# Up projection of a convolutional FFN as seven quarter products instead of eight, with sums on Pool, in smaller groups

### What does this kernel compute?

```python
D_MODEL, D_FF, SEQ, DEC_SEQ, CONV_W = 1024, 2816, 1024, 64, 3
def conv_ffn(x, prev_u, g_ffn, w_up, conv_w, conv_b, w_down):
    T = x.shape[1]
    u = rms_norm(x, g_ffn) @ w_up                     # 1024 -> 2 * 2816
    up = jnp.concatenate([prev_u, u], axis=1)
    c = conv_w[0] * up[:, :T] + conv_w[1] * up[:, 1:T + 1] + conv_w[2] * up[:, 2:T + 2] + conv_b
    a, b = jnp.split(c, 2, axis=-1)
    out = (jax.nn.silu(a) * b) @ w_down               # 2816 -> 1024
    return x + out, up[:, -(CONV_W - 1):]
```

### Which lines change?

Pairs 0 and 1 stay as they are. From pair 2 on the up projection is treated as a product of 2 x 2 quarters (the blocks `a` and `b`, two halves of the 1024 inputs, two halves of 544 frames) and is done by seven products of sums instead of eight products, Winograd's form of Strassen's algorithm. Each of the seven is 2 banks x 4 blocks x 3 passes = 24 matmuls of 272 columns. The sums of frames are made once, during the plain pairs (ACT scales, Pool subtracts, both halves are split off); the sums of weights are made on Pool for every pair; the results are summed by the evictions on VectorE and by adds on Pool, which also multiplies by `rstd4`. The scale of a pair's weights comes from a sum of squares (two ACT passes) instead of a maximum (VectorE). Taps, SiLU and gate product of a pair come during the next pair, or, for the last pair of a group, after it. Pool takes the low half of the gated products, and the groups are 4, 4, 4, 4, 3, 3, with weights of the down projection in tiles of their own (`wd`). Constants' semaphores are merged.

```diff
-GROUPS = [8, 7, 7]
+GROUPS = [4, 4, 4, 4, 3, 3]
+PLAIN = 2
+QUAD = 272
+HALF = 2 * QUAD
...
     @block.gpsimd
+        def weight_sums(q, stage):
+            for h in range(2):
+                pool.wait_ge(S[f"w3_s{h}"], stage * 16 + (64 + 16 * 9))
+            low, high = wraw3[0], wraw3[1]
+            pool.tensor_tensor(s_raw[1][:], low[:, 0:4, :], low[:, 4:8, :], ALU.add).then_inc(S["ss_d"], 1)
+            pool.tensor_tensor(s_raw[2][:], low[:, 0:4, :], high[:, 0:4, :], ALU.subtract).then_inc(S["ss_d"], 1)
...
+            def low_g(slot, f):
+                pool.wait_ge(S["gh_d"], f + 1)
+                for a, b, c in ((0, T_P, 0), (T_P, T, T_P + 2)):
+                    r = pool.tensor_tensor(gsp[1][:, slot, a:b], ct[1][:, c:c + b - a], gsp[0][:, slot, a:b].bitcast(F32),
+                                           ALU.subtract)
+                r.then_inc(S["gl_free"], 1)
+            def pair_sums(i, more):
+                q = i + q0
+                if more:
+                    pool.wait_ge(S["sl_d"], q * 7 + 7)
+                    weight_sums(q + 1, i + (stage0 + 1))
+                if not (isinstance(i, int) and i == 0):
+                    low_g(i + (n_plain - 1), i + (q0 + PLAIN - 1))
...
+                pool.tensor_tensor(ub[0][:, 2 + HALF:2 + T_P], u_three[:, 0:whole], p_five[:, 0:whole], ALU.add)
+                pool.tensor_tensor(ub[0][:, T_P + 4:TU], u_three[:, whole:HALF], p_five[:, whole:HALF], ALU.add
+                                   ).then_inc(S["sr_d"], 1)
+                pool.wait_ge(S["sr_d"], q * 7 + 1)
+                normalize(0, 1)
+                pool.wait_ge(S["sa_d"], q * 6 + 6)
+                pool.tensor_tensor(ub[0][:, 2:2 + HALF], u_three[:], p_four[:], ALU.add).then_inc(S["sr_d"], 1)
+                pool.wait_ge(S["sr_d"], q * 7 + 3)
+                normalize(0, 0)
+                pool.tensor_tensor(u_two[:], u_two[:], p_five[:], ALU.add).then_inc(S["sr_d"], 1)
+                pool.wait_ge(S["sv_d"], q * 8 + 6)
+                normalize(1, 0)
+                pool.wait_ge(S["sv_d"], q * 8 + 8)
+                normalize(1, 1)
...
     @block.tensor
+        def product(q, o, bank, free):
+            pe.wait_ge(S["sl_d"], q * 7 + (o + 1))
+            for c in range(2):
+                free(c)
+                for k in range(4):
+                    for x3, (a, b) in enumerate(PASSES):
+                        r = mm(bank[c][:, 0:QUAD], sp7[o][a][:, k, :], operand(o, b, k, c), k == 0 and x3 == 0,
+                               k == 3 and x3 == 2)
+                r.then_inc(S["st_f"], 1)
...
+            product(q, 0, banks_x, plain_done if begins and gi == 0 else free_after("sv_d", q * 8 + (3 - 8)))
+            if begins and gi == 0:
+                pe.wait_ge(S["tq_l"], 12)
+            product(q, 1, banks_y, down_done if begins else free_after("sv_d", q * 8 + (7 - 8)))
+            product(q, 2, banks_z, down_done if begins else free_after("sv_d", q * 8 + (5 - 8)))
+            if more:
+                pe.wait_ge(S["fp_d"], q + (6 + 1))
+                mm(psT[:, 2:3], ones_b[:], peak_b[:, 3:4], True, True).then_inc(S["fp_f"], 1)
+            product(q, 3, banks_x, free_after("sa_d", q * 6 + 1))
...
             pe.wait_ge(S["gl_free"], f0)
-            pe.wait_ge(S["up_free"], 6 * f0 + 6)
+            pe.wait_ge(S["sv_d"], 8 * q0)
+            pe.wait_ge(S["sa_d"], 6 * q0)
...
     @block.scalar
+            def seven(i, prev, follows):
+                q, f = i + q0, i + ff
+                act.wait_ge(S["fi_d"], f + 1)
+                if prev:
+                    seven_high(q, 6)
...
+                keep(q, 0, p_one, (psS[:, 0:512], psS[:, 512:1024]), "sv_d", q * 8 + (6 - 8))
+                if prev:
+                    act.wait_ge(S["sr_d"], q * 7)
+                    first_tap(1, f - 1)
+                    silu(f - 1)
+                for h in range(2):
+                    take_state(h, f)
+                if follows == "up":
+                    square_sums(q + 1, i + (stage + 1))
+                if prev:
+                    high_g(i + (n_plain - 1), f - 1)
+                keep(q, 2, p_five, (psO, psS[:, 1024:1536]), "sr_d", q * 7 + (5 - 7))
+                if follows == "up":
+                    for o in range(4):
+                        seven_high(q + 1, o)
...
     @block.vector
+            def seven(i, prev, follows):
+                q, f = i + q0, i + ff
+                if prev:
+                    two_taps(0, f - 1)
+                    seven_low(q, 6)
+                    two_taps(1, f - 1)
...
+                evict(q, 1, banks, p_one, whole(u_two, 0))
+                if prev:
+                    gate_product(f - 1)
+                if follows == "up":
+                    add_squares(q + 1)
+                    root_scale(q + 1)
+                    for o in range(2):
+                        seven_low(q + 1, o)
...
+                dve.wait_ge(S["sr_d"], q * 7 + 5)
+                evict(q, 6, banks, u_two, late_half)
...
+            two_taps(0, f0 - 1)
+            two_taps(1, f0 - 1)
+            gate_product(f0 - 1)
```

More of the change, by code:

```diff
@@ L727, in _ @@
             pool.dma_start(x_in[fb % 2][:], x_scr[fb]).then_inc(S[f"ld_xi{fb % 2}"], 16)
+        for k in range(4):
+            pool.wait_ge(S["tb_d"], k + 1)
+            one, three, two = t_work
+            pool.tensor_tensor(one, three, one, ALU.subtract).then_inc(S["tp_d"], 1)
+            pool.wait_ge(S["tp_d"], 4 * k + 1)
+            pool.tensor_tensor(three, three, two, ALU.subtract).then_inc(S["tp_d"], 1)
+            pool.wait_ge(S["tp_d"], 4 * k + 2)
+            pool.tensor_tensor(two, two, one, ALU.subtract).then_inc(S["tp_d"], 1)
+            pool.wait_ge(S["tp_d"], 4 * k + 3)
+            pool.tensor_tensor(t_last[:, k, :], t_last[:, k, :], two, ALU.subtract).then_inc(S["tp_d"], 1)
@@ new lines, in _ @@
+        pe.wait_ge(S["w3l"], 2 * KB + 1)
+        pe.wait_ge(S["up_free"], 6)
+        for k in range(KB):
+            pe.wait_ge(S["x2l"], k + 1)
+            for c, (c0, m) in enumerate(CHUNKS):
+                r = split_product(ring_u[c][:, 0:m], w_f[0], x2s, range(KB), slice(c0, c0 + m), 3 * k, 3 * k + 3)
+                if k == KB - 1:
+                    r.then_inc(S["up_f"], 1)
+            if k == 4:
+                sums4(KB - 1)
+        pe.wait_ge(S["sqrt4"], 3)
+        spread_peaks(psT[:, 0:1], 0, 4)
@@ L1100, in _ @@
+        up(0, 1, True)
+        up(1, 0, False)
+        up(1, 1, False)
+        q0, f0 = 0, 0
+        for gi, ng in enumerate(GROUPS):
+            n = ng - (PLAIN if gi == 0 else 0)
+            seven(0, q0, gi, n > 1)
+            if n > 2:
+                with pe.Fori(1, n - 1) as i:
+                    seven(i, q0, gi, True)
+            if n > 1:
+                seven(n - 1, q0, gi, False)
+            q0 += n
             f0 += ng
-            blk += 2 * ng
+            blk = PLAIN_BLOCKS + 8 * gi
@@ new lines, in take_state, with first_tap @@
+        def take_state(h, f):
+            act.wait_ge(S["u_free"], f * 2 + (h + 1))
+            copy(ub[h][:, T_P + 2:T_P + 4], state[:, f + FB * h, :]).then_inc(S["state_d"], 1)
+            act.wait_ge(S["state_d"], f * 2 + (h + 1))
+        def first_tap(h, f):
+            act.wait_ge(S["gl_free"], f + 1)
+            b = f + FB * h
+            act.activation(ct[h][:], ub[h][:, 2:TU], ACT.Identity, scale=taps[2][:, bass.ds(b, 1)],
+                           bias=cbias[:, bass.ds(b, 1)]).then_inc(S["ct_a"], 1)
@@ new lines, in silu, with high_g, square_sums @@
+        def silu(f):
+            act.wait_ge(S["u_free"], f * 2 + 3)
+            act.activation(ct[0][:], ct[0][:], ACT.Silu).then_inc(S["silu_d"], 1)
+        def high_g(slot, f):
+            act.wait_ge(S["gm_d"], f + 1)
+            copy(gsp[0][:, slot, 0:T_P], ct[1][:, 0:T_P])
+            copy(gsp[0][:, slot, T_P:T], ct[1][:, T_P + 2:TU - 2]).then_inc(S["gh_d"], 1)
+        def square_sums(q, stage):
+            for h in (1, 0):
+                act.wait_ge(S[f"w3_s{h}"], stage * 16 + (64 + 16 * 9))
+                wait(act, "wq_d", q * 2 + (1 - h))
+                act.activation(squares[:], wraw3[h][:].rearrange("p k c -> p (k c)"), ACT.Square,
+                               accum_out=w_sum[:, h:h + 1]).then_inc(S["wq_d"], 1)
@@ new lines, in t_high @@
+        def t_high(k):
+            act.wait_ge(S["tp_d"], 4 * k + 4)
+            copy(tt[0][0][:, k, :], t_work[0])
+            copy(tt[2][0][:, k, :], t_work[1])
+            copy(tt[1][0][:, k, :], t_work[2]).then_inc(S["tq_h"], 1)
+        act.activation(w_sum[:, 0:1], eps_t, ACT.Silu)
+        for f in range(PLAIN):
+            for h in range(2):
+                take_state(h, f)
+                if h == 0:
+                    t_values(2 * f)
+                act.wait_ge(S["up_free"], 6 * f + 3 * h + 9)
+                first_tap(h, f)
+                if f == 0:
+                    act.wait_ge(S[f"w3_s{h}"], 64 + 16 * 10)
```

(64 more changed lines are left out.)

567 lines of the change are left out of this document (346 added, 221 removed).

### What did one profiled run look like?

The page is one execution under the profiler, slowest core; times in us unless marked ns, Lnnn a source line. Parts: engine busy times, 40 slices in busy tenths (PEclk is TensorE's granted clock), DMA queues, the critical chain, the costliest instruction groups (busy, mean ns, idle before and its releaser), DMA issues.

```text
span 1900.3 us, 31172 instructions
## 1 busy us (share of the span) xinstructions
PE 1776.8 (94%) x12029; PEld 1311.1 (69%) x12029; DVE 1134.2 (60%) x2345; ACT 777.2 (41%) x1326; POOL 104.4 (5%) x176
## 2 busy tenths in 40 slices
PE   5989999999999999986999989999999999999997
PEld 3556666666666565655999966668976679766797
DVE  6465656656475757667553487774257753477621
ACT  5546555565555655656212244441013321132311
POOL 3110101010010000000000000000000000000011
PEclk9989999999999999997999999999999999999999
DMA  6250607051313132212342201111111111111121
GB/s 189 85 162 15 182 1 195 1 137 60 93 59 92 59 82 69 56 62 80 106 136 93 80 23 56 44 55 45 44 45 44 44 49 40 45 52 47 42 86 47
DMA packets 151098, 137.93 MB, mean 73 GB/s; under 512 B 7800, under 2 KB 133858, under 8 KB 150992
## 3 DMA queue, kind: packets, MB, share of 16 engines
q1 hardware_dynamic: 134176, 78.29, 15.2%
q0 software_dynamic: 16816, 58.18, 9.6%
HBM read 109.24 MB, written 27.21 MB: 72 GB/s over the span
## 4 chain that ended last, share of the span: by engine, by line
PE 76%; DVE 8%; ACT 6%; issue 5%; DMA 4%; POOL 1%; DVEq 0%; SPq 0%; ACTq 0%; POOLq 0%
PE bank L747 42%; PE psS L747 16%; PE psO L747 11%; PE psT L963 2%; DMA cum_s<-c_scr 2%; DMA gate<-gate_scr 1%; ACT sc L1384 1%; DVE sc L1873 1%; PE psT L747 1%; ACT pT_h L1152 1%; DVE peak_w L1615 1%; PE bank L775 1%; DMA x_tm<-in_x_prompt 1%; DVE m_a L1980 0%; ACT k_tm L1152 0%
## 5 line engine op out<-in xcount | busy, mean ns | idle before, releaser
L747 PE MATMUL bank<-xn_hi,w_h 128*128 128x364 f16 (+1 forms) x984 | 315.8, 321 | 7.6 <-DVE xn_lo L1602 2.4
L747 PE MATMUL bank<-xn_lo,w_h 128*128 128x364 f16 (+1 forms) x984 | 315.2, 320 | 0.0
L747 PE MATMUL bank<-xn_hi,w_l 128*128 128x364 f16 (+1 forms) x984 | 314.9, 320 | 0.0
L747 PE MATMUL psS<-x_h,wf_l 128*128 128x364 f16 (+1 forms) x528 | 167.5, 317 | 0.0
L747 PE MATMUL psS<-x_h,wf_h 128*128 128x364 f16 (+1 forms) x528 | 167.5, 317 | 0.0
L747 PE MATMUL psS<-x_l,wf_h 128*128 128x364 f16 (+1 forms) x528 | 167.5, 317 | 0.0
L1520 ACT ACTIVATE ct<-u,vecs 128x1090 f32<-128x1090 f32 x44 | 57.1, 1297 | 259.0 <-DVE u L2097 233.4
L747 PEld LDWEIGHTS bank<-xn_hi,w_h 128*128 128x128 f16 x984 | 97.1, 99 | 70.8 <-issue 9.6
L747 PEld LDWEIGHTS bank<-xn_hi,w_l 128*128 128x128 f16 x984 | 97.1, 99 | 56.6 <-issue 1.8
L747 PEld LDWEIGHTS bank<-xn_lo,w_h 128*128 128x128 f16 x984 | 97.2, 99 | 49.5 <-issue 1.5
L1602 DVE SCALAR_TENSOR_TENSOR pT_l<-psT,pT_h 128x1024 f16<-128x1024 f32 (+8 forms) x72 | 54.4, 756 | 117.9 <-ACT pT_h L1152 117.7
(11 more groups left out here) (371 smaller groups left out, 4197.3 us busy)
## 6 DMA issues: line engine op xcount, KB each, us to landing
wraw<-in_w_up SPq DMA_DIRECT2D x44, 512.0 KB, 3.9
wraw<-in_w_in SPq DMA_DIRECT2D x41, 512.0 KB, 7.7
gate<-gate_scr POOLq DMA_DIRECT2D x16, 544.0 KB, 4.5
wraw<-in_w_down SPq DMA_DIRECT2D x16, 448.0 KB, 3.8
cum_s<-c_scr POOLq DMA_DIRECT2D x8, 544.0 KB, 8.5
x_scr<-xT POOLq DMA_DIRECT2D x8, 544.0 KB, 7.7
sqq<-rt_scr SPq DMA_DIRECT2D x16, 272.0 KB, 4.3
sqk<-rt_scr SPq DMA_DIRECT2D x16, 272.0 KB, 5.5
```

What stands on the lines that cost most here:

```text
L747: return pe.matmul(out, w, x, start=first, stop=last, **kw)
```

### How long did it take before?

| | |
|---|---|
| runs, median of 3 | 1902.83 us (1901.15 to 1903.01) |
| profiled execution, span | 1900.3 us (its own time; no other is kept for it) |
| TensorE matmul busy | 1776.8 us (94%), 12029 matmuls |
| VectorE busy | 1134.2 us (60%) |
| ACT busy | 777.2 us (41%) |
| Pool busy | 104.4 us (5%) |
| chain that ended last | PE 76%, DVE 8%, ACT 6%, issue 5%, DMA 4%, POOL 1% |
| waits of PE, 1340 to 1900 us, longest entries | 5.8 us (the final transposes), 2.7 us, 1.7 us |

### What was expected?

TensorE was taken to bound the FFN. From 1902.8 us, minus 56 saved, plus 46 (group ends), 19 (squares), 17 (down to up) and 13 (first pair) gave 1942 us; predicted 1940 us, 1908 to 1970, slower 0.84.

### Faster or slower?

New time over old: 1.0934, so slower.

The changed kernel takes 2078.22 us (median of 4, 2077.69 to 2078.94) where the kernel before took 1901.99 us in the same comparison (4 runs, 1898.81 to 1903.01): the ratio is 1.0934, with a 95% interval from 1.0916 to 1.0952. It is 176 us slower; 1940 us was forecast, with 1970 us as the upper bound.

What follows compares the result with a forecast made beforehand.

Steps and rivals of the forecast that it cites:

- Pool's price: Low half on Pool at a group's end: estimated 1.1 to 2.5 us, from an iota of the same width at 1.05 us.
- Middle pairs: Inside a group, TensorE waits before the fourth product for the sums of squares: 2.4 us in eight pairs, 19 us.
- Group ends: Last product's 11.5 us chain, covered by few down matmuls: six ends at 6.4 to 7.8 us, 0.9 us for banks; 46 us.
- First pair of seven: It waits 13 us for its scale, weights and token sums, made after the last plain eviction.
- From down back to up: Both weight blocks and two squares must come within one down step: 3.5 us, five times, 17 us.
- The gain: Up projection: 168 matmuls of 272 columns at 0.113 us make 19.0 us against 21.8 us a pair; twenty pairs save 56 us.
- The way to the other side: Ends cost only 4 us each and squares come in time: 1884 us; faster was given 0.12.

### Why was the prediction wrong?

The direction was right and the size was not: 38 us slower was forecast and 176 us was measured. The main cause is that the change puts about 20 us of two-input Pool instructions beside VectorE in every pair. Pool and VectorE hold each other up, and the pair then lasts as long as a loop through both queues and not as long as the matmuls. This is shown from both sides. With Pool's instructions cut to 8 columns from the second group on, the changed kernel took 1994.8 us instead of 2078.2, 83 of the 176 us, and a group of four pairs took 146.8 us instead of 164.0. The kernel before with small groups went from 1953.6 to 2044.1 us by 12 adds a pair on Pool that nobody waited for. The rest of the loss is the smaller groups (52 us) and the start of the seven products in the first group (44 us, where Pool was not cut and how much of it is Pool's stays open).

Point by point:

- **The step that failed: Pool's price.** The prediction took Pool from an iota, 1.1 to 2.5 us for a tile of 1088 columns, put it only into the chain at a group's end, and counted VectorE's work by rows in which Pool did nothing ("VectorE worked 76 us of those 100, so each pair has some 5 us of slack"). The low half took 2.35 us for its 1024 prompt columns and stayed in that range. But Pool's instructions together are busy 20.5 us in a pair of 26.9 us, and VectorE's splits of 512 columns grew from 0.75 us to 0.92 and 1.11 us on average, a four-column copy up to 1.27 us. VectorE was busy 21.4 to 22.0 us in a middle pair, where 168 matmuls need 19.4 us, and 16.5 us with Pool cut: the slack was gone.
- **Middle pairs, 19 us forecast.** The wait for the sum of squares was named rightly, but sized with undisturbed engines and for 8 pairs: 2.4 us each. It was 4.1 to 6.2 us in 13 pairs, about 67 us, since a group's first pair also waited, for weights loaded late. With Pool cut it was 1.9 to 2.6 us in the cut groups. The order of the squares was not the cause: with them moved ahead, waits of the same total stood before products that wait for evictions, and the kernel took 2085.5 us.
- **Group ends, 46 us forecast.** 54 us were waited (30.2 for the last low half, 23.5 before the first down matmul), so the sum came near. That is partly luck, for its parts did not hold: not 0.9 but 4 us went until the banks were free. With Pool's add for the seventh eviction moved to the front this fell to 5.2 us in all, and the wait for the last low half rose to 55.6 us. The groups alone, in the kernel before, cost 52 us.
- **First pair of seven, 13 us forecast.** About 30 us: 13.8 us for the sums of frames, 4.3 us for the scale and first weights, and 3.9 and 7.7 us in the plain pairs, whose ACT and VectorE queues carry the preparation. Preparing in another order won 5 us. With slow matmuls, the changed kernel was 44 us behind the kernel before with small groups when the first group's down product got going.
- **From down back to up, 17 us forecast.** Only 7 us there; the late weights were waited for one step later, in the first pair (counted above).
- **The gain, 56 us forecast.** 48 us by the count of matmuls over the whole FFN. The pace of 272 columns is 0.1155 us, not 0.1133 us, which the share of 272 in 364 columns gave; that is 7 us in 20 pairs.
- **The clock, not in the sum at all.** The prediction priced all matmuls at full clock. After waits of 4 to 6 us, and with Pool cut also after most waits of 1.9 to 2.6 us, the granted clock fell to its lower level, 1.2 GHz of 2.4 GHz, and the matmuls behind them ran at it: after a wait of 5.3 us some 17 matmuls of 272 columns started 0.227 us apart, and those behind them 0.115 us. Slow matmuls took 60 us more than in the kernel before. Filling the waits with idle matmuls brought 44 of them back and only 13 us of time, because the waits grew by 30 us.
- **The way to the other side**, ends of 4 us each, "because Pool runs at VectorE's pace and the engines' orders overlap": Pool's subtraction of 544 columns took 1.34 us at its fastest lines, 2.5 ns a column, and VectorE's gate product of 1090 columns 1.29 us, 1.2 ns a column. The ends cost 8.6 to 9.7 us each. Nor did other orders help: two changes of order together won 9 us.

The terms that were measured add up: 164 us more waits, 60 us more slow matmuls and 48 us less of matmuls at full pace make 176 us. How the 83 us of Pool part into its own time in the chain and its hold on VectorE was not measured in the changed kernel; in a group of four, VectorE's busy time and the group's length fell by the same 17 us when Pool was cut. Even without Pool's weight the form hardly pays. With Pool cut behind the first group the kernel is 41 us slower than the kernel before with the same groups: it loses 44 us in the first group and wins 4 us in all the others together, since its saved matmuls go into waits and slow matmuls there too. Seven products with groups of 8, 7 and 7 and sums on an engine other than Pool were not tried.

### What carries over to other kernels?

Before work is moved to Pool, take VectorE's slack in the stage and not Pool's: two-input Pool instructions of 544 columns were nearly free within that slack (6 a pair, 5 us in all) and dear beyond it (12 a pair, 90 us), even when nobody waited for them. A scheme that saves an eighth of the matmuls has to be priced by the queues that it adds to: here 2.4 us of matmuls in a pair of 21.8 us were bought with 20 us of Pool, which raised VectorE's busy time from about 17 to about 22 us. And if a new order only moves a wait to another line at the same length, the order isn't the limit: look for the engines that take turns.

### What did the runs show of the hardware that was not expected?

- VectorE and Pool exclude each other by instruction: a four-column copy took 1304 ns beside Pool's adds and 165 ns without them. Pool is held up as well: a subtraction of 544 columns took 1.34 us on average at two lines of the preparation of the sums of frames, and the add of that size 1.85 us on average in the run with 12 adds a pair. Evictions from PSUM with one tensor in SBUF were not held up (582 and 594 ns).
- Pool needs about twice VectorE's time a column with two inputs (2.5 against 1.2 ns). The Trainium skill, "GPSIMD Engine Reference", section "3.1 Elementwise — side-by-side cycle accounting", gives a ratio of 1.96 for a two-input add of 2048 fp32 columns; these rows, with 2.1, agree nearly.
- The granted clock fell after waits of 4 to 6 us between stretches of dense matmuls, and with Pool cut after most waits of 1.9 to 2.6 us as well (0.62 in the 3 us behind one of 2.5 us). Its mean in the FFN went from 1.00 to 0.90, and back to 0.97 when idle matmuls filled most of each wait.
